# Early loads of small tensors moved from ScalarE's queue into SyncE's, x tile 3 ahead of head 0's key chunk, own columns scaled on ScalarE

**Trace summary.** The page is one execution under the profiler, slowest core; times in us unless marked ns, Lnnn a source line. Parts: engine busy times, 40 slices in busy tenths (PEclk is TensorE's granted clock), DMA queues, the critical chain, the costliest instruction groups (busy, mean ns, idle before and its releaser), DMA issues.

```text
span 423.5 us, 6621 instructions; the slowest of 8 cores (412.9 to 423.8 us)
## 1 busy us (share of the span) xinstructions
PE 396.0 (94%) x2873; PEld 359.8 (85%) x2873; DVE 176.5 (42%) x404; ACT 100.5 (24%) x179; POOL 50.8 (12%) x57
## 2 busy tenths in 40 slices
PE   2499999999999999999999989898999999999993
PEld 2388999999978887767799979687999999999993
DVE  0008979398489313645502381505631211111104
ACT  0125771010200115715354030431130000020000
POOL 1000000100279830160001000000000000000001
PEclk9979999999999999999999999999999999999999
DMA  7999950800350440749999956328589988998001
GB/s 156 253 312 336 344 205 1 299 0 2 101 190 22 126 123 2 260 170 321 330 355 341 368 176 252 116 93 303 180 265 292 292 293 289 296 298 287 2 0 51
DMA packets 15145, 85.74 MB, mean 202 GB/s; under 512 B 2111, under 2 KB 2771, under 8 KB 6412
## 3 DMA queue, kind: packets, MB, share of 16 engines
q1 hardware_dynamic: 11088, 70.94, 49.5%
q0 software_dynamic: 2928, 12.84, 9.3%
q10 hardware_dynamic: 1100, 1.55, 1.7%
HBM read 83.56 MB, written 1.74 MB: 201 GB/s over the span
## 4 chain that ended last, share of the span: by engine, by line
PE 87%; DMA 5%; DVE 4%; ACT 3%; issue 1%; ACTq 0%; DVEq 0%
PE PS L1549 18%; PE PS L1563 9%; PE PS L1420 9%; PE PS L1179 5%; PE PS L1319 5%; DMA RAW<-in_weights 5%; PE PS L1202 4%; PE PS L1147 4%; PE PS L1149 4%; PE PS L1148 4%; PE PS L1302 4%; PE PS L1304 4%; PE PS L1303 3%; PE PS L1262 2%; PE PS L1211 2%; PE PS L1334 1%
## 5 line engine op out<-in xcount | busy, mean ns | idle before, releaser
L1549 PE MATMUL PS<-HX,RAW 128*128 128x132 f32 x704 | 80.4, 277 | 1.8 <-DVE HX L1024 1.6
L1549 PEld LDWEIGHTS PS<-HX,RAW 128*128 128x128 f32 x704 | 79.6, 190 | 2.5 <-issue 1.7
L1420 PE MATMUL PS<-HX,RAW 128*128 128x132 f32 x384 | 44.5, 277 | 1.2 <-DVE HX L1008 0.8
L1420 PEld LDWEIGHTS PS<-HX,RAW 128*128 128x128 f32 x384 | 43.7, 190 | 2.1 <-issue 2.0
L1563 PE MATMUL PS<-HID,RAW 128*128 128x132 f32 x352 | 39.8, 276 | 0.0
L1563 PEld LDWEIGHTS PS<-HID,RAW 128*128 128x128 f32 x352 | 39.7, 190 | 0.0
L831 DVE SCALAR_TENSOR_TENSOR CY<-GLU,VECS,CY 128x162 f32<-128x162 f32 x120 | 36.1, 378 | 0.0
L1147 PE MATMUL PS<-XLH,WH 128*128 128x344 f32 x96 | 31.6, 329 | 0.0
L435 POOL DMA_INDIRECT RAW<-in_cache_k,IDX x16 | 30.3, 1894 | 4.9 <-issue 4.9
L1149 PE MATMUL PS<-XLH,WL 128*128 128x344 f32 x96 | 30.8, 321 | 0.0
L1148 PE MATMUL PS<-XLH,WH 128*128 128x344 f32 x96 | 30.8, 321 | 0.0
(11 more groups left out here) (261 smaller groups left out, 524.6 us busy)
## 6 DMA issues: line engine op xcount, KB each, us to landing
RAW<-in_weights SPq DMA_DIRECT2D x62, 1024.0 KB, 5.6
X<-in_x SPq DMA_DIRECT2D x8, 529.0 KB, 25.9
RAW<-in_weights ACTq DMA_DIRECT2D x4, 256.0 KB, 10.5
MR<-in_mem SPq DMA_DIRECT2D x4, 256.0 KB, 9.3
CMK<-in_cache_mem_k POOLq DMA_DIRECT2D x1, 1024.0 KB, 25.7
CMV<-in_cache_mem_v POOLq DMA_DIRECT2D x1, 1024.0 KB, 28.8
H<-in_own POOLq DMA_DIRECT2D x1, 528.0 KB, 23.8
BIAST<-bias_rows POOLq DMA_DIRECT2D x1, 512.0 KB, 9.7
```

Source lines behind the costliest of these rows:

```text
L1420: x = pe.matmul(PS[:, (0 if a else 4) + n, 0:TOK], w[:, cols], HX[:, k, :], start=(i % 2 == 0 and j == 0), stop=(i % 2 == 1 and j == 3))
L1549: x = pe.matmul(PS[:, GU_BANK[f % 4] + n, 0:TOK], w[:, cols], HX[:, k, :], start=(k == 0), stop=(k == KT - 1))
```

**Starting point.**

- time, median of 3 runs: 426.45 us (426.38 to 427.7)
- the profiled execution: 426.08 us; spans of the cores 412.9 to 423.8 us
- spans of cores 0 to 7: 423.5, 416.6, 417.6, 420.7, 421.4, 412.9, 423.8, 412.9 us
- TensorE's busy time in the first 25 us, cores 0 to 7: 11.35, 18.71, 16.05, 17.78, 11.99, 19.29, 11.24, 18.59 us
- TensorE matmul busy, core 0: 396.0 us, 94% of the span
- VectorE, ScalarE busy, core 0: 176.5 us (42%), 100.5 us (24%)
- DMA, core 0: 85.74 MB, mean 202 GB/s

**Reference program.**

```python
def mem_kv(mem, w_xk, w_xv):              # keys and values of 256 memory tokens
    return mem @ w_xk, mem @ w_xv
def trunk_layer(h, ...):
    xn = rms_norm(h, n_mix_pre)           # x * rsqrt(mean(x^2) + eps) * g
    u = xn @ w_in                         # [q | k | v | glu_a | glu_g]
    ...                                   # differential attention with a relative bias, convolution
    merged = concatenate([att * beta_att, conv * beta_conv])
    h = h + rms_norm(merged @ w_out, n_mix_post)
    h = h + rms_norm(cross_attention(rms_norm(h, n_x_pre), mem_k, mem_v, w_xq, w_xo), n_x_post)
    xf = rms_norm(h, n_ffn_pre)
    return h + rms_norm((silu(xf @ w_gate) * (xf @ w_up)) @ w_down, n_ffn_post)
```

**Patch.** The five loads of `VECS`, `CONST`, `MASK`, `TAB` and `HOT` leave ScalarE's queue and are spread over SyncE's. Chunk `xk` 3 and x tile 3 now come ahead of the chunk (`k`, 0), and ScalarE and VectorE treat tile 3 ahead of the split. `XS` is made by ScalarE instead of VectorE. VectorE's low halves of tiles 0 and 1 now come ahead of the table rows, and the page indices behind the last tile.

```diff
@@ sync
             chunk(AT["xk", 1])
+            sp.dma_start(VECS[:, :], io["vecs"]).then_inc(vecs_in, 16)
             x_tile(0)
             chunk(AT["xk", 2])
             x_tile(1)
+            sp.dma_start(TAB[0:NBUCKET, :], io["table"]).then_inc(tab_in, 16)
+            sp.dma_start(HOT[:, :], io["hot"]).then_inc(tab_in, 16)
             x_tile(2)
+            chunk(AT["xk", 3])
+            x_tile(3)
+            sp.dma_start(CONST[:, :], io["const"]).then_inc(const_in, 16)
             chunk(AT["k", 0])
-            chunk(AT["xk", 3])
-            for k in range(3, KT):
+            for k in range(4, KT):
                 x_tile(k)
+            sp.dma_start(MASK[:, :], io["mask"].to_broadcast([P, 8])).then_inc(mask_in, 16)
@@ scalar
                 act.activation(SQX[k % 2][:, :] if k else SSX[:, :], X[:, k, :], ACT.Square, scale=D ** -0.5).then_inc(x_sq, 1)
+                act.activation(XS[:, k, :], X[:, k, OWN:XC], ACT.Copy, scale=vec("mix_pre", k)).then_inc(x_own, 1)
                 act.activation(XH[:, k, :], X[:, k, :], ACT.Copy, scale=vec("mix_pre", k)).then_inc(x_hi, 1)
...
-            act.dma_start(VECS[:, :], io["vecs"]).then_inc(vecs_in, 16)
-            act.dma_start(CONST[:, :], io["const"]).then_inc(const_in, 16)
-            act.dma_start(MASK[:, :], io["mask"].to_broadcast([P, 8])).then_inc(mask_in, 16)
-            act.dma_start(TAB[0:NBUCKET, :], io["table"]).then_inc(tab_in, 16)
-            act.dma_start(HOT[:, :], io["hot"]).then_inc(tab_in, 16)
...
             x_square(2)
+            x_square(3)
             split("k", 0)
-            for k in range(3, KT):
+            for k in range(4, KT):
                 x_square(k)
@@ vector
             def x_low(k):
                 dve.wait_ge(x_in[k], 16)
-                dve.tensor_scalar(XS[:, k, :], X[:, k, OWN:XC], vec("mix_pre", k), None, ALU.mult).then_inc(x_own, 1)
...
             dve.memset(TAB[NBUCKET:NBUCKET + 1, :], 1.0).then_inc(tab_ok, 1)
+            x_low(0)
+            x_low(1)
             dve.wait_ge(tab_ok, 1)
...
-            x_low(0)
-            dve.wait_ge(pt_in, 16)
-            dve.wait_ge(const_in, 16)
-            dve.tensor_scalar(IDX[:, 0:PAGES], ...)
-            dve.tensor_scalar(IDX[:, PAGES:PAGES + 4], ...)
-            x_low(1)
             x_low(2)
...
             dve.tensor_copy(SDB[:, :], PS[:, 0, 0:TOK]).then_inc(tables_ok, 1)
+            x_low(3)
             split("k", 0)
...
-            for k in range(3, KT):
+            for k in range(4, KT):
                 x_low(k)
+            dve.wait_ge(pt_in, 16)
+            dve.tensor_scalar(IDX[:, 0:PAGES], ...)
+            dve.tensor_scalar(IDX[:, PAGES:PAGES + 4], ...)
```

More of the change, by code:

```diff
@@ L762, in _ @@
                     dve.tensor_copy(rows, TAB[:, :]).then_inc(tab_ok, 1)
-            x_low(0)
-            dve.wait_ge(pt_in, 16)
-            dve.wait_ge(const_in, 16)
-            dve.tensor_scalar(IDX[:, 0:PAGES], PTAB[:, 0:PAGES], float(P), const("iota"), ALU.mult, ALU.add).then_inc(idx_ok, 1)
-            dve.tensor_scalar(IDX[:, PAGES:PAGES + 4], PTAB[:, PAGES:PAGES + 4], 32.0, const("quarter"), ALU.mult, ALU.add)\
-                .then_inc(idx_ok, 1)
-            x_low(1)
             x_low(2)
@@ L784, in _ @@
                                      op0=ALU.mult, op1=ALU.add).then_inc(lam_v, 1)
-            for k in range(3, KT):
+            for k in range(4, KT):
                 x_low(k)
+            dve.wait_ge(pt_in, 16)
+            dve.tensor_scalar(IDX[:, 0:PAGES], PTAB[:, 0:PAGES], float(P), const("iota"), ALU.mult, ALU.add).then_inc(idx_ok, 1)
+            dve.tensor_scalar(IDX[:, PAGES:PAGES + 4], PTAB[:, PAGES:PAGES + 4], 32.0, const("quarter"), ALU.mult, ALU.add)\
+                .then_inc(idx_ok, 1)
             dve.wait_ge(x_lo, KT)
```

**After the run.** Change in run time: -0.57%.

The changed kernel takes 425.41 us (median of 19 runs) beside 427.9 us for the kernel before on the same chip; the ratio is 0.9943, with a 95% interval of 0.9924 to 0.9962. Measured again on another chip it was 0.9918 (0.9889 to 0.9947). So it is faster by 0.6 to 0.8%, 2.4 to 3.5 us, in the direction of the forecast and by about twice its 1.4 us.

A forecast was written before the change was run, and what follows sets the result against it. The prediction took the arrival of the first weights to bound the kernel; 0.8 us from the wait for chunk 1 and perhaps 0.6 us more sum to about 1.4 us, for a forecast of 425.0 us, range 422.2 to 427.4.

The forecast's parts named there:

- its 1.4 us: Forecast gain, all on the path: 0.8 us wait for memory chunk 1 removed plus perhaps 0.6 us from chunks 0 and 2.
- Chunk 1 about 1 us sooner, 0.8 us of waiting removed: At the start: memory key chunk 1 lands about 1 us sooner, which removes TensorE's 0.8 us wait for it.
- Some 0.6 us more from chunks 0 and 2: At the start: fewer rival transfers for memory chunks 0 and 2 win perhaps 0.6 us more.
- From 24.25 us on nearly without a gap: Behind the first waits, TensorE works from 24.25 us nearly without a gap to head 0's keys at 49.19 us.
- The later key chunk "just holds": Head 0's key chunk, landing at about 41.8 us, is through VectorE by some 47.7 us, just ahead of TensorE at 47.8 us.

**Why the prediction was right, and where it fell short.**

**The main cause, by the times, is the move of the five small loads off ScalarE's queue.** With that alone (and the page indices moved with it) the kernel took 0.9915 of the time before (0.9888 to 0.9942), as much as the whole change (0.9943 and 0.9918 in two measurements). With the whole change except the new order of memory key chunk 3, x tile 3 and head 0's key chunk it took 0.9930 (0.9900 to 0.9960). Chunk 3 alone put ahead of the key chunk gave 0.9962 (0.9922 to 1.0001), and the whole change with the loads left on ScalarE's queue 0.9961 (0.9929 to 0.9993). So the gain is there without the new order, and about half of it is gone without the move of the loads, by the middles of intervals that overlap a little. In the traces the loads act on memory key chunk 1: with them, or one of them, or 512 KB of other data on that queue, TensorE waited for it on 33 of 56 cores, 0.84 us in the mean; without, on 4 of 32, 0.08 us. The Trainium skill, in "DMA: Bandwidth & Descriptors", Issuing engines are not separate DMA queues, says that transfers issued by different engines run on the same 16 DMA engines and interleave; the return of the wait with VECS alone on ScalarE's queue (1.56 us on the slowest core) agrees.

**Chunk 1 about 1 us sooner, 0.8 us of waiting removed: the wait went, but the traces don't show the late cores ahead for it.** The three traces of the kernel before have 0.68 us of this wait per core (16.3 us on 24 cores), the two of the changed kernel 0.04 (0.7 us on 16). Chunk 1 lands 0.6 us sooner in the mean of all cores (at 18.0 instead of 18.7 us), but its matmuls begin only 0.2 us sooner (18.9 instead of 19.1 us). On the late cores (the later one of each pair of cores; the latest of them sets the time) they begin at 23.0 us instead of 22.7: the wait for chunk 1 fell from 0.8 to 0.1 us there, but the waits ahead of it, for `mem` and chunk 0, rose from 11.4 to 12.0 us in all, which may be chance in five traces.

**Some 0.6 us more from chunks 0 and 2: not found.** On the late cores the wait for the parts of chunk 0 was 4.0 us in the mean of the three traces before, and 4.5 us in the two after; for chunk 2 it was 0.0 and 0.1 us. The loads stood behind chunk 0 in their queue, as the prediction had said itself.

**"From 24.25 us on nearly without a gap": the step that failed.** It was read from one core of one execution. In the same execution other cores waited 1.8 and 2.1 us for chunk 3, and their 32 matmuls behind it took longer than the 7.17 us of a core at its full clock (TensorE's timeline, cores 1 and 3):

```profile
32.89 8.56 PE L1179 MATMUL PS<-MR,RAW 128*128 128x256 f32 x32 [1.77 <-DMA RAW<-in_weights]
...
35.42 8.79 PE L1179 MATMUL PS<-MR,RAW 128*128 128x256 f32 x32 [2.09 <-DMA RAW<-in_weights]
```

In a slower execution all eight cores waited, up to 2.6 us; the latest there lost 2.27 us to the wait and 1.4 us to matmuls at a granted clock of 0.57 behind it, and began head 0's keys at 50.88 us. Chunk 3 stood behind the key chunk in the queue. On the late cores of the three traces before, this term took 1.1 us of waiting and 0.75 us of longer matmuls in the mean; in the two traces of the changed kernel it took nothing. It was missing from the sum of 1.4 us, where 2.4 to 3.5 us were measured. The stretch from chunk 1's matmuls to head 0's keys, which holds it, took 24.9 us on the late cores before and 23.4 us after, while the part ahead of it won nothing there. The new order ends the wait for chunk 3 (none on 48 cores of six traces). Whether the move of the loads eases it is not shown: its mean with the loads moved was 0.51 us in two traces, but the three traces of the kernel before lie at 0.58, 0.71 and 1.55 us.

The core that the step was read from loses time too, without a gap: the 64 matmuls that begin at 24.25 us take 16.35 us, where core 5 of the same execution takes 13.98 us at a granted clock of 1.00. Their first 4.7 us ran at the lower level of 1.2 GHz (core 6; the granted clock is the third figure from the end):

```profile
24.20:28.90 4.70, 4.64 (x11) 3.75 (x12) 0.58 (x6) 1.45 (x2) 0.00 (x0) 0.50 1.02 339
```

The change leaves this loss as it was: the slowest core of its first trace takes 16.20 us there.

**The later key chunk "just holds": mostly.** On six of the eight late cores in the two traces of the changed kernel head 0's keys begin without a wait for it; on one TensorE waits 0.31 us, and on the slowest of its run, at 425.8 us, 1.15 us. That the tiles behind it stay on time goes with the work taken off VectorE and tile 3 ahead of the split of the key chunk: with chunk 3 alone moved ahead of the key chunk, TensorE waited 1.1 to 2.6 us for the low halves of the x tiles on every core, and the kernel took 0.9962 (0.9922 to 1.0001).

**The time itself was hit partly by luck.** The forecast of 425.0 us takes 1.4 us from the 426.45 us of three runs. Over 19 runs the kernel before took 427.9 us, 1.45 us more, and the gain was at least 1 us larger than forecast; the two errors nearly cancel in 425.41 us.

**Why the parts don't add.** The loads alone gave 0.9915 on one chip; on another, chunk 3 alone ahead of the key chunk gave 0.9962 and the whole change 0.9918. A reading of the traces, not shown by itself: with the loads gone the order still ends a wait for chunk 3, but the later key chunk gives a part of it back. The kernel with all of the change but the order took 0.9930, the same within the intervals.

**What stays open.** In which stage the move of the loads wins its time: by the times it brings the whole gain, but in its one trace, of its slowest run, the late cores still lose 0.65 us of waiting and 1.2 us of longer matmuls at chunk 3 and begin head 0's keys at 48.2 us in the mean, where the three traces before have 47.6. How the cost divides among the five loads: VECS alone brings back the waits for chunk 1, but its time (0.9962, 0.9927 to 0.9998) and its late cores point different ways. And the traces are few: head 0's keys on the late cores begin 1.2 us sooner in the mean (47.6 us in three traces, 46.4 in two), while the spans of the late cores over the runs of the second measurement show 2.2 us.

**What to carry to other kernels.**

At the start, when the DMA engines are some 0.9 busy, a small load that isn't needed yet can hold up a large one that is, also from another engine's queue (225 KB on ScalarE's queue brought back waits of 1.6 to 1.9 us for a 1 MB chunk on SyncE's): put the loads in one queue in the order of first use. When one transfer is moved ahead of another, follow the one that falls back through all its readers, or the engine behind it gives the gain back. With a time set by the latest of eight cores, read all the cores, and more than one execution, before a stretch is called free of gaps.

**What the runs showed of the hardware that was not expected.**

The two cores of a pair end some 8 us apart (6.9 to 8.7 us in the first trace of the changed kernel; a median of 8.2 us over 48 pairs of its second measurement). The traces put this in the first 25 us, where one core of the pair moves 280 to 290 GB/s and the other 220 to 240 with their DMA engines nearly equally busy (0.85 to 0.91); which one leads changes from run to run. In some runs a pair shares evenly (258 and 251 GB/s on cores 2 and 3 of the first profile before, spans 417.6 and 420.7 us).

A short wait can cost more than itself, and its length alone doesn't tell: with the loads alone moved, 1.40 us of idle time before chunk 3 was followed by 6.2 us at a granted clock of 0.50 and 3.0 us of longer matmuls on one core, and 0.46 us by 1.7 us of longer matmuls on another, where waits of 0.7 us, and some of over 2 us, left the granted clock at 1.00.
